# Hybrid decode step in fp32: the new keys' scores of the cached attention on 128 latent rows, between the first two halves of the cached keys; root, squares and scaling of the second norm in another order

## The chip, the cores and the metric

The kernel runs on one core of one Trainium2 chip. The metric is the device time of one execution in microseconds (us); lower is better. The kernel before takes 1409.38 us, the median of three runs (1407.66, 1409.38 and 1411.36 us). The engines of the core work side by side and meet only through semaphores: TensorE (PE, with its weight loads as PEld), VectorE (DVE), ScalarE (ACT), GpSimd (POOL) and SyncE (SP), which issues most of the DMAs.

## The reference, cut to what matters

One decoder layer is applied to a prompt of 1024 tokens and to 8 samples of 8 tokens each, which see 4096 cached positions. The part of the samples' attention that the change touches:

```python
q_lat = einsum('bshd,chd->bshc', q_nope, w_uk)                     # C = 256 latent channels
s_past = (einsum('bshc,btc->bhst', q_lat, lat_past) + einsum('bshr,btr->bhst', q_rope, kr_past)) * SCALE
s_new  = (einsum('bshc,btc->bhst', q_lat, lat) + einsum('bshr,btr->bhst', q_rope, k_rope)) * SCALE
s_new  = where(causal, s_new, NEG_INF)
p = softmax(concatenate([s_past, s_new], -1))                      # over 4096 + 8 keys
o_lat = einsum(p[..., :T], lat_past) + einsum(p[..., T:], lat)
```

and the norm behind the output projection, which feeds the MLP:

```python
x = x + gate1 * (concatenate([pool_out, attn_out], -1) @ w_out)
h2 = rmsnorm(x, g_mlp) * (1.0 + scale2) + shift2                   # x * rsqrt(mean(x*x) + EPS)
x = x + gate2 * (square(relu(h2 @ w_up)) @ w_down)
```

## The kernel before, in words

The order of the work is written out by hand, one instruction list for each engine, with semaphores between them. Activations lie transposed: channels on the 128 partitions, tokens along the free dimension.

**Prompt attention** (from 206 us on). `scores` on PE, `maximum` on DVE, the exponentials on ACT, a scaling on POOL, `turn` and `values` on PE, over 8 heads times 8 tiles of queries. Before the first maximum, DVE adds the two halves (high and low parts) of the 64 sample latents into `latq` (L2251). Here the 256 channels are folded onto 32 partitions, 8 groups of 32 channels side by side, in four instructions of 32 partitions each.

**Cached attention** (399 to 575 us). For each of 8 samples the 4096 keys come in four pages of 1 MB that POOL's gathers fetch (`gather`, L739). A sample is worked on in two halves: `HALVES` is 16. For a half `m`, DVE transposes two pages in blocks of 32 by 32 (`keys_turned`), PE makes the scores (`key_scores(m)`: 64 matmuls with 32 contraction rows and 256 columns, 8 more for the rotary part; each shows as two passes in the trace, for which the row counts stand), DVE copies them from PSUM to a slot of `s_sb` with their maximum (`scores_out(m)`), `maximum5` joins the maxima of both halves and of the new keys, ACT takes the exponentials (L1730), PE transposes them (`turn_probs`) and multiplies them with the pages (`times_latents`). `s_sb` has three slots, and half `m` uses slot `m % 3`.

The 8 new keys of all samples are scored once, in `new_scores` on PE: for each sample 8 matmuls over 32 channels each (`latq` against the latent queries in `qd`), one for the rotary part, and one transpose of the mask at the end. DVE adds the mask and takes the maxima in `new_out` (L2309 to L2312). On PE the order is `key_scores(0)`, `key_scores(1)`, `new_scores()`, then the loop. On DVE it is `scores_out(0)`, `keys_turned(4)`, `rotary_turned(1)`, `keys_turned(5)`, `scores_out(1)`, `new_out()`, `maximum5(0)`, then `keys_turned(6)`.

**Tail** (575 us to the end). The output projection and the MLP are 9 stages of Strassen's products, 28 steps each, numbered `j` from 0; a step is 24 matmuls of 128x272 (L1335). ACT rounds the operands of a step to their high parts (`high(j)`, L1794 and L1771), DVE makes the low part of the activations (`x_low(j)`, L2421), POOL that of the weights. Four steps are a phase, whose results DVE adds into the residual stream `xT` (`kept(phase)`, L2440). The second norm lies between stage 0 and stage 1 and is interleaved with steps 19 to 39, in two halves of the tokens: ACT squares (`squares`, L1828), DVE adds the squares of eight channel tiles (`add_squares`, L2486 to L2492), PE multiplies the sum by ones in the middle of steps 24 and 32 (`step_with_total`, L1360), ACT takes the root of the total (`root`, L1835 and L1836), DVE inverts it (`inverse`, L2497) and scales eight tiles (`scale_h`, L2502), and ACT adds the shift (`shift`, L1843). In `step_with_total` the root frees the two banks for the last 6 matmul groups of the step. At step 27 ACT has `squares(1, 1)`, which waits for the residuals of the samples, ahead of `root(0)`.

## Time and profile before

| | |
|---|---|
| median of the runs | 1409.38 us (1407.66 to 1411.36) |
| the profiled execution | 1408.65 us |
| its span, first to last instruction | 1406.8 us |
| PE busy | 1329.1 us, 94% |
| DVE busy | 1028.5 us, 73% |
| ACT busy | 676.7 us, 48% |
| POOL busy | 436.2 us, 31% |

All times inside the kernel are counted from the start of the span. The profiled execution took 1.85 us more than its span. A busy share says how long an engine had an instruction under way; in a stretch of one kind of work the row for the stretch is of more use than the share of the whole. PEclk is the clock that TensorE was granted, as a share of 2.4 GHz: it has two levels, 1.00 (2.4 GHz) and 0.50 (1.2 GHz), and a value between them is a mixture within the stretch.

### The profile page before, as it was taken

The page shows a single profiled execution, that of the slowest core. Times are in us where ns is not written, and L with a number is a line of the kernel's source. Part 1 is how long each engine was busy: PE and PEld are TensorE (multiplying, and loading weights), DVE is VectorE, ACT ScalarE, POOL GpSimd, SP SyncE. Part 2 cuts the span into 40 slices and gives each one's busy share as a digit, 9 for nine tenths or more (in the row PEclk, how much of TensorE's full clock was granted, in tenths as well). Part 3 has the DMA queues.
Part 4 walks back from the last instruction along what each step waited for, and adds up shares of the span by engine and source line. Part 5 has one row for each costly group of instructions (what it writes and reads, how often), then busy time and mean ns, then how long its engine had stood idle before and what let it go on. Part 6 is the DMA issues. An engine that isn't in the chain of part 4 may idle for free. (4 is left out here: it accounts for less than half of the span.)

```text
span 1406.8 us, 29276 instructions
## 1 busy us (share of the span) xinstructions
PE 1329.1 (94%) x11700; PEld 1202.1 (85%) x11700; DVE 1028.5 (73%) x1725; ACT 676.7 (48%) x1371; POOL 436.2 (31%) x351
## 2 busy tenths in 40 slices
PE   6999989999989999898879999999999999999997
PEld 4899877666766766797879999999999999999996
DVE  4855756565566785698886897859978698786984
ACT  5521555555412332435566634665446744467354
POOL 0032032222231221563345150523405143163320
PEclk9899999999988999999899999999999999999998
DMA  9712133323583776774057374653737456386104
GB/s 348 279 53 62 68 123 107 132 86 111 185 310 136 257 250 210 237 182 121 1 113 165 91 150 120 134 138 76 163 97 152 117 114 155 91 180 121 31 1 127
DMA packets 94417, 196.78 MB, mean 140 GB/s; under 512 B 14375, under 2 KB 21491, under 8 KB 90051
## 3 DMA queue, kind: packets, MB, share of 16 engines
q0 software_dynamic: 29520, 84.94, 26.7%
q1 hardware_dynamic: 63537, 109.89, 23.8%
q8 instruction: 94, 1.54, 0.4%
q14 instruction: 40, 0.33, 0.1%
q10 hardware_dynamic: 1226, 0.08, 0.1%
HBM read 178.86 MB, written 13.79 MB: 137 GB/s over the span
## 5 line engine op out<-in xcount | busy, mean ns | idle before, releaser
L1335 PE MATMUL psa<-x_hi,w_hi 128*128 128x272 f32 x2016 | 589.5, 292 | 24.9 <-DVE xT L2440 8.0
L1335 PE MATMUL psa<-x_hi,w_lo 128*128 128x272 f32 x2016 | 584.8, 290 | 0.0
L1335 PE MATMUL psa<-x_lo,w_hi 128*128 128x272 f32 x2016 | 584.1, 290 | 0.0
L1335 PEld LDWEIGHTS psa<-x_hi,w_hi 128*128 128x128 f32 x2016 | 384.6, 191 | 29.9 <-issue 24.0
L1335 PEld LDWEIGHTS psa<-x_hi,w_lo 128*128 128x128 f32 x2016 | 384.1, 191 | 0.0
L1335 PEld LDWEIGHTS psa<-x_lo,w_hi 128*128 128x128 f32 x2016 | 383.7, 190 | 0.2
L765 POOL TENSOR_TENSOR w_lo<-quarter,w_hi 128x512 fp32r<-128x512 f32 x168 | 260.5, 1559 | 233.4 <-ACT w_hi L1771 233.2
L1771 ACT ACTIVATE w_hi<-quarter 128x512 fp32r<-128x512 f32 x252 | 156.3, 620 | 2.5 <-POOL quarter L752 2.5
L2440 DVE SCALAR_TENSOR_TENSOR xT<-psa,modT,xT 128x272 f32<-128x272 f32 (+1 forms) x280 | 117.4, 476 | 0.0
L1794 ACT ACTIVATE x_hi<-t_sum 128x544 fp32r<-128x544 f32 x72 | 47.6, 661 | 119.7 <-PE psa L1335 96.3
L772 POOL TENSOR_SCALAR prob<-prob,rden 128x128 f32<-128x128 f32 (+3 forms) x64 | 47.6, 745 | 132.9 <-DVE rden L2220 132.5
L1794 ACT ACTIVATE x_hi<-t_tmp 128x544 fp32r<-128x544 f32 x71 | 47.0, 662 | 85.0 <-PE psa L1335 67.0
L1682 ACT ACTIVATE prob<-psa,nmx 128x128 f32<-128x128 f32 (+3 forms) x64 | 47.3, 740 | 70.6 <-DVE nmx L2237 69.9
L2421 DVE TENSOR_TENSOR x_lo<-t_tmp,x_hi 128x544 fp32r<-128x544 f32 x71 | 63.3, 892 | 18.7 <-ACT x_hi L1794 18.6
L2237 DVE TENSOR_REDUCE nmx<-psa 128x1 f32<-128x128 f32 (+3 forms) x64 | 48.2, 754 | 34.7 <-PE psa L1095 34.5
L2421 DVE TENSOR_TENSOR x_lo<-t_sum,x_hi 128x544 fp32r<-128x544 f32 x72 | 61.1, 849 | 14.0 <-ACT x_hi L1794 13.2
L760 POOL DMA_DIRECT2D quarter<-in_w_down x21 | 28.1, 1410 | 139.0 <-DVE w_lo L2424 126.4
L2421 DVE TENSOR_TENSOR x_lo<-h_all,x_hi 128x544 fp32r<-128x544 f32 x48 | 34.8, 724 | 46.3 <-ACT x_hi L1794 46.3
L2421 DVE TENSOR_TENSOR x_lo<-g_all,x_hi 128x544 fp32r<-128x544 f32 x48 | 34.8, 725 | 41.7 <-ACT x_hi L1794 41.5
L1794 ACT ACTIVATE x_hi<-h_all 128x544 fp32r<-128x544 f32 x48 | 31.8, 662 | 60.8 <-PE psa L1335 60.2
L760 POOL DMA_DIRECT2D quarter<-in_w_up x20 | 25.8, 1389 | 107.9 <-DVE w_lo L2424 106.4
L1299 PE MATMUL psa<-page,pT 128*64 128x256 f32 x512 | 59.0, 383 | 0.0
(327 smaller groups left out, 2373.8 us busy)
## 6 DMA issues: line engine op xcount, KB each, us to landing
quarter<-in_w_down POOLq DMA_DIRECT2D x21, 1024.0 KB, 10.0
quarter<-in_w_up SPq DMA_DIRECT2D x20, 1024.0 KB, 5.5
quarter<-in_w_down SPq DMA_DIRECT2D x20, 1024.0 KB, 5.9
quarter<-in_w_up POOLq DMA_DIRECT2D x20, 1024.0 KB, 10.7
wmod<-in_w_mod SPq DMA_DIRECT2D x8, 2048.0 KB, 9.1
wm<-in_w_mod SPq DMA_DIRECT2D x4, 2048.0 KB, 19.4
quarter<-in_w_out SPq DMA_DIRECT2D x5, 1024.0 KB, 8.6
x_scr<-xT SPq DMA_DIRECT2D x1, 4352.0 KB, 19.5
```

The lines of the kernel that those rows point to most:

```text
L760: g.dma_start(quarters[b][:, :, :], w_part(w, PARTS[w][b][n]), accum_op=ALU.add).then_inc(sem(f"added_in{b}"), 16)
L765: g.tensor_tensor(w_lo[j % 4][:, :], w_piece(j), w_hi[j % 4][:, :].bitcast(F32), ALU.subtract).then_inc(sem("w_low"), 1)
L772: g.tensor_scalar(prob[:, i % 3, :n], prob[:, i % 3, :n], rden[:, i % 4:i % 4 + 1], 1.0, ALU.mult, ALU.mult)\
L1299: mm = pe.matmul(bank(2)[64 * h:64 * h + 64, 0:C], pT[:, j % 2, t, h, :], page_buf[PAGE_SLOTS[NPAIR * b + j]][:, 4 * h + t, :], start=(j = ...
L1335: mm = pe.matmul(tail_bank(p, i)[:, 0:HB], a[:, i * P:i * P + P], x[:, HB * p:HB * p + HB], start=(m in OPENS and k == 0 and q == 0), stop ...
L1682: act.activation(prob[:, i % 3, 0:n], psa[:, 2048 + 1024 * (i % 2):2048 + 1024 * (i % 2) + n], ACT.Exp, bias=nmx[:, i % 4:i % 4 + 1], accu ...
L1771: act.activation(w_hi[j % 4][:, :], w_piece(j), ACT.Copy).then_inc(sem("w_high"), 1)
L1794: act.activation(x_hi[j % 4][:, :], x_piece(j), ACT.Copy).then_inc(sem("x_high"), 1)
L2237: v.reduce_max(nmx[:, i % 4:i % 4 + 1], psa[:, 2048 + 1024 * (i % 2):2048 + 1024 * (i % 2) + n], axis=AX_X, negate=True)\
L2421: tt(x_lo[j % 4][:, :], x_piece(j), x_hi[j % 4][:, :].bitcast(F32), ALU.subtract).then_inc(sem("x_low"), 1)
L2440: v.scalar_tensor_tensor(out=xT[:, c, c0:c0 + N], in0=out[:, 0:N], scalar=modT[:, gate, 0:1], in1=xT[:, c, c0:c0 + N], op0=ALU.mult, op1=A ...
```

## The change

In the cached attention, `latq` keeps the latents as they lie, 128 channels on 128 partitions in two groups; one DVE instruction of 128 partitions makes it. `new_scores` multiplies it with `q_f`, the latent queries before they are spread into `qd`: for each sample 2 matmuls over 128 channels in place of 8 over 32. It stands between `key_scores(0)` and `key_scores(1)`. So that `q_f` is still whole at that time, the slots of `s_sb` are rotated (half `m` uses slot `(m + 2) % 3`), and `q_f` and `qsT` are placed closer together.

In the second norm, `root(0)` stands ahead of `squares(1, 1)` on ACT; an activation with Sqrt on one column of `rr` is issued after step 23; the sum of squares is split into `add_pairs` and `add_squares`, the second of which comes one step later for the second group (25 in place of 24); and DVE's `scale_h` of steps 28 to 33 comes before the sums of squares of the same step.

```diff
-    qsT = at("qsT", [DQ, H * TS], F32, X0 + 20992)
-    q_f = at("q_f", [P, CC, 1280], F32, X0 + 17920)
+    qsT = at("qsT", [DQ, H * TS], F32, X0 + 23040)
+    q_f = at("q_f", [P, CC, 768], F32, X0 + 17920)
...
-    latq = at("latq", [RG, CB, TS], F32, H0 + 32768)
+    latq = at("latq", [P, CC, TS], F32, H0 + 32768)
...
             pe.wait_ge(sem("mod_ev"), H + 4)
+            pe.wait_ge(sem("q_f_ev"), 2)
+            pe.wait_ge(sem("latq"), 1)
             for b in range(NB):
                 new = slice(b * NS, b * NS + NS)
-                for c in range(CB):
-                    pe.matmul(bank(3)[0:64, new], wide_queries(c, b, slice(0, RG)), latq[:, c, new],
+                for c in range(CC):
+                    pe.matmul(bank(3)[0:64, new], q_f[:, c, 64 * b:64 * b + 64], latq[:, c, new],
                               start=(c == 0), stop=False)
...
         key_scores(0)
+        new_scores()
         key_scores(1)
-        new_scores()
...
             if j == 23:
                 squares(1, 0, 8 * 5)
+                act.activation(rr[:, 0:1], eps[:, :], ACT.Sqrt)
             if j == 27:
+                root(0)
                 squares(1, 1, 8 * 6, 1)
-                root(0)
...
-        for r in range(4):
-            rows = slice(RG * r, RG * r + RG)
-            tt(latq[:, r:r + 5:4, :], latT_hi[rows, :, TP:T].bitcast(F32), latT_lo[rows, :, TP:T].bitcast(F32), ALU.add)\
-                .then_inc(sem("latq"), 1)
+        tt(latq[:, :, :], latT_hi[:, :, TP:T].bitcast(F32), latT_lo[:, :, TP:T].bitcast(F32), ALU.add).then_inc(sem("latq"), 1)
...
-            v.tensor_scalar(s_sb[:, m % 3, :].rearrange("q (j r k) -> q r j k", r=4, k=RG),
+            v.tensor_scalar(s_sb[:, (m + 2) % 3, :].rearrange("q (j r k) -> q r j k", r=4, k=RG),
...
-        def add_squares(n):
+        def add_pairs(n):
 
             row_half, half = SQUARED[n]
             s = h_all[:, 4 * row_half:4 * row_half + 4, HT * half:HT * half + HT]
             v.wait_ge(sem("n_sq"), n + 1)
             chain(tt(s[:, 0:2, :], s[:, 0:2, :], s[:, 2:4, :], ALU.add))
+
+        def add_squares(n):
+
+            row_half, half = SQUARED[n]
+            s = h_all[:, 4 * row_half:4 * row_half + 4, HT * half:HT * half + HT]
             if n % 2 == 0:
...
             t_begun(j)
+            if 28 <= j < 34:
+                scale_h(0, (6, 7, 0, 1, 2, 3)[j - 28])
             if j in (20, 24, 31, 32, 244, 248):
-                add_squares((20, 24, 31, 32, 244, 248).index(j))
+                add_pairs((20, 24, 31, 32, 244, 248).index(j))
+            if j in (20, 25, 31, 32, 244, 248):
+                add_squares((20, 25, 31, 32, 244, 248).index(j))
             if j == 27:
                 inverse(0)
                 scale_h(0, 4)
                 scale_h(0, 5)
-            if 28 <= j < 34:
-                scale_h(0, (6, 7, 0, 1, 2, 3)[j - 28])
```

The lines of the changed kernel are numbered two to five higher from `new_scores` on. On PE, at the start of the cached attention, stands before (`keys_a` and `keys_b` are the transposed keys of the first and the second half of a sample, L1257 the rotary part, L1281 the first transpose of probabilities; of the eight pairs of L1268 and L1270 one is shown):

```order
L1249 MATMUL psa<-keys_a,qd 64x256 x64
L1257 MATMUL psa<-pkr_177,qr 64x256 x8
L1249 MATMUL psa<-keys_b,qd 64x256 x64
L1257 MATMUL psa<-pkr_177,qr 64x256 x8
L1268 MATMUL psa<-latq,qd 64x8 x8
L1270 MATMUL psa<-krn,qr 64x8
L1271 MATMUL psa<-ident,mask_new 64x8
L1281 MATMUL psa<-ident,s_sb 128x128 x4
```

and now, one of the eight pairs again:

```order
L1249 MATMUL psa<-keys_a,qd 64x256 x64
L1257 MATMUL psa<-pkr_177,qr 64x256 x8
L1270 MATMUL psa<-latq,q_f 64x8 x2
L1272 MATMUL psa<-krn,qr 64x8
L1273 MATMUL psa<-ident,mask_new 64x8
L1249 MATMUL psa<-keys_b,qd 64x256 x64
L1257 MATMUL psa<-pkr_177,qr 64x256 x8
L1283 MATMUL psa<-ident,s_sb 128x128 x4
```

The 25 matmuls of the new keys (73 before) stand ahead of the second half of the cached keys, and the first transpose of probabilities follows that half directly.

On ACT, around the first root of the second norm, stands before (the `x_hi`, `w_hi` rows are the last of step 27 and the first of step 28; `h_all<-xT` are squares, `h_all<-h_all,modT` is a shift):

```order
L1794 ACTIVATE x_hi_204<-cat 128x544 [waits at_ev,o_sum,unit_mm]
L1771 ACTIVATE w_hi_196<-quarter_186 128x512 [waits xin3,unit_mm]
L1828 ACTIVATE h_all<-xT 128x4x544 [waits tok_root,unit_kept]
L1835 ACT_TABLE_LOAD
L1835 ACTIVATE rr<-psa,eps 128x272 [waits n_total]
L1836 ACTIVATE rr<-psa,eps 128x272
L1843 ACTIVATE h_all<-h_all,modT 128x544 [waits n_t]
L1794 ACTIVATE x_hi_201<-h_all 128x544 [waits h_ready,step_mm]
```

and now, with the rows behind step 23 first:

```order
L1830 ACTIVATE h_all<-xT 128x4x544 [waits unit_kept]
L1892 ACT_TABLE_LOAD
L1892 ACTIVATE rr<-eps 128x1
L1796 ACTIVATE x_hi_201<-cat 128x544 [waits at_ev,o_sum,step_mm]
L1796 ACTIVATE x_hi_204<-cat 128x544 [waits at_ev,o_sum,unit_mm]
L1773 ACTIVATE w_hi_196<-quarter_186 128x512 [waits xin3,unit_mm]
L1837 ACTIVATE rr<-psa,eps 128x272 [waits n_total]
L1838 ACTIVATE rr<-psa,eps 128x272
L1830 ACTIVATE h_all<-xT 128x4x544 [waits tok_root,unit_kept]
L1845 ACTIVATE h_all<-h_all,modT 128x544 [waits n_t]
```

The table load has moved from between the squares and the root to behind the squares of step 23, four steps earlier, and the root no longer stands behind the squares that wait for the samples' residuals.

On DVE, at steps 31 to 33, stands before (L2486 to L2492 are the sums of squares, L2502 the scaling, L2421 the low parts):

```order
L2486 TENSOR_TENSOR h_all<-h_all 128x2x544 [waits n_sq]
L2488 TENSOR_TENSOR h_all<-h_all 128x544 [waits dve_chain]
L2502 SCALAR_TENSOR_TENSOR h_all<-xT,A_56,rr 128x544
L2421 TENSOR_TENSOR x_lo_205<-h_all,x_hi_201 128x544 [waits x_high]
L2486 TENSOR_TENSOR h_all<-h_all 128x2x544 [waits n_sq]
L2490 TENSOR_TENSOR h_all<-h_all 128x544 [waits dve_chain]
L2492 TENSOR_TENSOR h_all<-h_all 128x544 [waits dve_chain]
L2502 SCALAR_TENSOR_TENSOR h_all<-xT,A_56,rr 128x544
L2421 TENSOR_TENSOR x_lo_206<-h_all,x_hi_202 128x544 [waits x_high]
```

and now:

```order
L2507 SCALAR_TENSOR_TENSOR h_all<-xT,A_56,rr 128x544
L2486 TENSOR_TENSOR h_all<-h_all 128x2x544 [waits n_sq]
L2493 TENSOR_TENSOR h_all<-h_all 128x544 [waits dve_chain]
L2421 TENSOR_TENSOR x_lo_205<-h_all,x_hi_201 128x544 [waits x_high]
L2507 SCALAR_TENSOR_TENSOR h_all<-xT,A_56,rr 128x544
L2486 TENSOR_TENSOR h_all<-h_all 128x2x544 [waits n_sq]
L2495 TENSOR_TENSOR h_all<-h_all 128x544 [waits dve_chain]
L2497 TENSOR_TENSOR h_all<-h_all 128x544 [waits dve_chain]
L2421 TENSOR_TENSOR x_lo_206<-h_all,x_hi_202 128x544 [waits x_high]
```

The scaling of a tile comes ahead of the two or three sums in its step, and behind the low part of the step, where the sums stood.

## Rows read from the trace of the kernel before

**Rows 1.** Timeline of PE, start of cached attention: start, us, engine, line, op, count, idle before.

```profile
399.31 3.71 PE L1249 MATMUL psa<-keys_a,qd 32*64 32x256 f32 x128
...
406.82 6.65 PE L1249 MATMUL psa<-keys_b,qd 32*64 32x256 f32 x128 [3.37 <-DVE s_sb L2302]
...
413.73 1.04 PE L1268 MATMUL psa<-latq,qd 32*64 32x8 f32 x16
...
430.58 5.03 PE L1249 MATMUL psa<-keys_a,qd 32*64 32x256 f32 x128
```

**Rows 2.** Timeline of DVE and ACT in the same stretch.

```profile
410.04 2.27 DVE L2287 STREAM_TRANSPOSE keys_a<-page 128x2048 f32<-128x2048 f32 x1
...
414.04 1.22 DVE L2302 TENSOR_SCALAR_CACHE_REDUCE s_sb<-psa 128x1024 f32<-128x1024 f32 x1 [1.73 <-PE psa L1257]
...
427.26 0.16 DVE L2309 COPY stat<-psa 64x8 f32<-64x8 f32 x1 [11.99 <-PE psa L1271]
...
428.67 0.72 ACT L1730 ACTIVATE s_sb<-s_sb,stat 128x512 f32<-128x512 f32 x1 [28.64 <-DVE stat L2321]
```

**Rows 3.** Windows: stretch, length, busy PE, PEld, DVE, ACT, POOL, PEclk, DMA, GB/s.

```profile
407.00:408.00 1.00, 1.00 (x24) 0.70 (x31) 1.00 (x1) 0.00 (x0) 0.00 (x0) 0.50 0.99 418
...
417.00:418.00 1.00, 1.00 (x12) 1.00 (x11) 0.00 (x0) 0.00 (x0) 0.00 (x0) 0.50 0.82 291
...
450.00:500.00 50.00, 50.00 (x1042) 35.75 (x1048) 37.77 (x47) 14.41 (x41) 11.69 (x13) 1.00 0.72 251
...
668.00:673.00 5.00, 5.00 (x26) 5.00 (x26) 4.09 (x4) 1.91 (x4) 0.00 (x0) 0.57 0.00 0
...
686.00:693.00 7.00, 6.97 (x56) 6.75 (x54) 6.64 (x7) 3.95 (x7) 3.01 (x2) 1.00 0.00 0
```

**Rows 4.** Instructions of line L1391: durations, first and last start, shape.

```profile
L1391 PE MATMUL psa<-oT,wuv_all x32: 222/222/270, 583.2 to 584.2; 128*64 128x64 f32 x32
```

**Rows 5.** DMA issues from 399 to 405 us: median us to landing.

```profile
page<-in_cache_latent,idx POOLq DMA_INDIRECT x5, 11.6
```

**Rows 6.** Timeline of PE around the second norm.

```profile
658.92 1.16 PE L1360 MATMUL psa<-h_all,ones 128*128 128x272 f32 x4 [1.92 <-DVE xT L2440]
...
666.61 0.59 PE L1335 MATMUL psa<-x_hi,w_hi 128*128 128x272 f32 x1 [4.27 <-ACT rr L1836]
...
680.36 0.36 PE L1335 MATMUL psa<-x_hi,w_hi 128*128 128x272 f32 x1 [1.20 <-DVE xT L2440]
...
696.70 1.70 PE L1360 MATMUL psa<-h_all,ones 128*128 128x272 f32 x3 [3.73 <-ACT g_all L1851]
...
714.66 0.57 PE L1335 MATMUL psa<-x_hi,w_hi 128*128 128x272 f32 x1 [3.40 <-DVE g_all L2450]
```

**Rows 7.** Timeline of ACT around the second norm.

```profile
662.36 2.02 ACT L1828 ACTIVATE h_all<-xT 128x2176 f32<-128x2176 f32 x1 [4.15 <-DVE xT L2461]
664.40 1.28 ACT L1835 ACT_TABLE_LOAD   x1
...
695.90 2.38 ACT L1851 ACTIVATE g_all<-psa 128x272 f32<-128x272 f32 x8
...
700.09 0.47 ACT L1835 ACTIVATE rr<-psa,eps 128x272 f32<-128x272 f32 x1
```

**Rows 8.** Timeline of DVE around the second norm.

```profile
666.59 3.55 DVE L2497 RECIPROCAL rr<-rr 128x544 f32<-128x544 f32 x1 [3.68 <-ACT rr L1836]
...
672.53 0.73 DVE L2421 TENSOR_TENSOR x_lo<-h_all,x_hi 128x544 fp32r<-128x544 f32 x1 [0.87 <-ACT x_hi L1794]
...
679.66 0.21 DVE L2439 TENSOR_TENSOR acc_s<-psa,acc_s 128x64 f32<-128x64 f32 x1
...
693.16 0.78 DVE L2502 SCALAR_TENSOR_TENSOR h_all<-xT,A,rr 128x544 f32<-128x544 f32 x1
```

**Rows 9.** Timeline of DVE and PE before the first maximum of the prompt attention.

```profile
204.47 1.89 DVE L2251 TENSOR_TENSOR latq<-latT_hi,latT_lo 32x128 f32<-32x128 f32 x4
...
207.10 0.44 PE L1093 MATMUL psa<-kT_hi,qT_hi 96*128 96x384 f32 x1 [2.21 <-ACT prob L1682]
```

6 lines of the change are left out of this document (3 added, 3 removed).

## The prediction

> **What bounds the kernel now.** I read the page first. PE is busy for 94% of the span of 1406.8 us, so time can come only from stretches in which PE waits, or in which other engines wait for work of PE's that could be done at another time. The list of PE's waits over the whole span is short, and its entries fall into three places that the change touches. I then read each place in the timeline of PE, and beside it the engine that PE waits for, and last the windows, for the granted clock. The profiled execution took 1408.65 us, 0.73 us less than the median of 1409.38; the sum below is made against it.
>
> First, the start of the cached attention. PE makes the scores of the first half from 399.31 us, then waits 3.37 us for DVE, makes the second half from 406.82 us, and from 413.5 us the scores of the new keys [rows 1]. The reader is to see what DVE does meanwhile: it has copied the second half's scores by 415.3 us (414.04 + 1.22) and then sits idle for 11.99 us, until the mask's transpose, the last matmul of the new keys. The first exponential starts at 428.67 us, with ACT idle for 28.64 us before it [rows 2]. So for some 12 us the kernel hangs on matmuls with 8 columns. Later the cached attention is PE's: from 450 to 500 us PE is busy for all 50 us at the full clock, with the DMA engines at 0.72 [rows 3]. What the start loses or wins is kept to its end.
>
> Second, the second norm. PE waits 4.27 us at 666.61 for the root and 3.73 us at 696.70 for ACT, which had started step 34 late; between them 1.20 us, and behind them 3.40 us for DVE [rows 6].
>
> Third, a small one: PE waits 2.21 us at 207.10 us for the first exponential of the prompt attention, for which DVE's maximum stands behind the four instructions of `latq` [rows 9].
>
> **The first exponential of the cached attention.** Removed from the path are the 73 matmuls of the new keys, two passes each, from 413.5 to 427.2 us. Added ahead of the second half are 25 matmuls: 16 over 128 rows and 8 over 32 rows, 48 passes, and the transpose. The waits that are added are met long before: `q_f`, `latq` and the last modulation are ready when the first half runs. Behind the block on PE's queue stands `key_scores(1)`, which waits anyway for DVE until 406.82 us; PE is free from about 403.46 us. The old pass cost 0.065 us at full clock (1.04 over 16) [rows 1]. A pass with 128 rows and 64 weight columns is not in this place of the trace. The nearest row is L1391, 32 passes of 128x64 in about 1.0 us, 0.033 each [rows 4], but with 64 columns and alternating halves of the array. From above, I bound it by the old pass at the low clock, twice 0.065, so 0.13. I take 0.065, since the new passes share with the old ones that all go to the same 64 output rows and 8 columns. Then the block is 48 x 0.065 + 0.2 = 3.3 us and ends at 406.8 us, just under the cover of the wait. With 0.033 it ends at about 405.3, and nothing changes; with 0.13 it takes 6.5 us, ends at 410.0 and delays the second half by 3.2 us. Some of the tail may already run at the low clock; I charge 0.3 us.
>
> From there the chain is read off: second half as measured, DVE's copy at 414.04 us, 1.22 us, then what stood between DVE's first instruction of `new_out` and the exponential, 428.67 - 427.26 = 1.41 us. That is 416.67 us, 12.0 us earlier than 428.67 [rows 2]. Can DVE do it? Its `keys_turned(5)` ends at 410.04 + 2.27 = 412.31, before 414.04. Are pages there? The next two transposes come right behind the maximum, at 416.7 us in place of 428.7. Their pages were issued between 399 and 405 us and took 11.6 us in the median to land [rows 5], so about 413 us; the later pages are needed only after the third half. All later gathers wait for PE's own progress, so they move with it.
>
> The clock. The second half took 6.65 us for the same 128 passes that took 3.71 us in the first, at a granted clock of 0.50 (1.2 GHz) from 407 us on, behind a wait of 3.37 us; and the clock was at 0.50 again at 417 us, in the midst of the small matmuls [rows 1, 3]. The changed order puts small matmuls into that wait, which the second stretch shows to be no protection: I keep 6.65 us. It also leaves PE without work from about 414 to 417.6 us, so the third half, which took 5.03 us partly at the low clock, may take more of it; between 5.03 and 6.65 I take 0.5 us as the charge. The Trainium skill ("TensorE: Matmul & The Clock Gate", section "HAM oscillation — how this bites in real kernels") says that a long enough wait between bursts of matmuls throttles the array, so that the next burst starts cold; this speaks against a change that takes matmuls out of a stretch in which PE would else be idle, and the trace agrees, with 6.65 against 3.71 us behind 3.37 us of idleness.
>
> Sum of this part: 12.0 - 0.3 - 0.5 = 11.2 us earlier. Bounds: below, with passes of 0.13, 12.0 - 3.2 - 0.5 = 8.3; above, with a clock that stays at 2.4 GHz, the copy can start at 412.31 (DVE is then the late one), which gives 13.7, and the third half takes 3.71 in place of 5.03, 1.3 more: 15.0.
>
> **The second norm.** On ACT the first root stood behind the squares, which wait for the samples' residuals until 662.36 us and take 2.02, and behind the table load of 1.28 us; PE's total was there at about 660.0 us [rows 6, 7]. Now the table load and its dummy (together some 1.5 us) lie behind step 23. What hides them is that ACT is three steps ahead of PE: it had waited for PE before each of steps 25 to 27. DVE gets its sums one step later, so its residuals of the phase begin some 0.65 us later, since the sums (2.4 us) now stand ahead of one low part more; the total is at 660.7 and the root done at 661.6 us, in place of 666.56. PE has 18 passes of 0.125 us to do in between and does not wait. So the 4.27 us go, and the slow clock behind them. But what is late next is DVE: its inverse can begin when the residuals of the samples and one low part are done, about 663.5 us in place of 666.59, and the chain of inverse, scaling, shift, high and low part that ends at 672.53, and the residuals of the next phase at 679.66, are bound to it [rows 8]. They come 3.1 us earlier. PE would be done with steps 24 to 27 at 672.4 us, and waits for those residuals until 677.2 us: the wait at 680.36 grows from 1.20 to about 4.8 us, and 3.1 us are won there. Behind such a wait the clock falls, as behind the 4.27 us: 26 passes in 5.00 us at a clock of 0.57, against 56 in 7.00 us at 1.00 [rows 3]. A passage of 24 passes at the low clock cost 2.5 us (0.23 in place of 0.125 each), and I charge that to the next steps. PE then ends step 31 at about 677.2 + 12.6 + 2.5 = 692.3 us, in place of 693.0.
>
> The second root is won by the other edit. DVE's scaling at 693.16 stood behind 4.8 us of sums; ACT's shift waited for it, and behind that on ACT's queue everything until 695.90, when it could take PE's results, and the root at 700.09 [rows 7, 8]. Now that scaling comes first. ACT can take the results as soon as PE has them, 692.3; then 2.3 us for them, 0.9 for the shift and 1.1 for step 35's high parts: root at 696.5, 3.6 us earlier. The sums are done at about 690.9 and don't hold. PE's wait of 3.73 mostly goes, but the one for DVE at 714.66 grows by as much, since inverse, scaling, the samples' norm and the residual of the phase hang on the root; they come 3.6 us earlier and with them the rest of the tail, which is PE's.
>
> So I take 3.6 us. Bounds: 1.0, if the low clock lasts twice as long (another 2.5 us) and nothing catches up; 6.0, if the clock stays up and only DVE's chain counts (root at 694.3).
>
> **latq.** Four instructions took 1.89 us on the path [rows 9]; one of 128 partitions has as many elements in each partition. The old mean is 0.47 us, and the first of the four, beside a busy POOL, was the longest; at 1.0 us it saves 0.9 us, which is less than the 2.21 us that PE waits there. Bounds 0.3 (the loop behind it absorbs the rest) and 1.6 (only one of the four remains, at some 0.3).
>
> **Sum.** 11.2 + 3.6 + 0.9 = 15.7 us, so 1408.65 - 15.7 = 1393.0 us. The bounds together: 8.3 + 1.0 + 0.3 = 9.6, 1399.1 us; 15.0 + 6.0 + 1.6 = 22.6, 1386.1 us.
>
> **Rivals.** (a) The clock stays at 2.4 GHz through the second half, since PE then has no idle stretch there, as it had: 15.0 + 3.6 + 0.9 gives 1389.2 us. For it: the wait of 3.37 us is filled. Against: 0.50 at 417 us under small matmuls. 15 in 100. (b) The new passes are dear (0.13) or the clock falls under them, and the second half starts 3 us late: 8.3 in place of 11.2, 1395.9 us. 12 in 100. (c) The norm gives nothing: DVE, busy through, and the low clock behind the grown wait eat it all; 1408.65 - 12.1 = 1396.6 us. For it: both waits only move from ACT to DVE in my own reckoning. Against: ACT had nothing else to do while it waited for the scaling that now comes 4.8 us earlier. 10 in 100. (d) The other side: the low clock, once there at 414 us, stays through the cached attention. Each half would cost 2.9 us more (6.65 - 3.71), so from 6 slow halves on it outweighs the 15.7 us, and with all 14 that remain it is 41 us: 1434 us. For it: the start of this stage is where the clock falls, and the new order leaves PE idle there for longer at a stretch. Against: at 450 to 500 us it was at 1.00 after a worse start. 2 in 100. (e) The change doesn't do what it says, because pages or DVE's transposes hold the first exponential back to where it was: then only 4.5 us remain, 1404.2 us. Against: landing times and 412.31 above. 3 in 100.
>
> **How the numbers follow.** The forecast has 58 in 100 and lies at 1393.0 us; its own range is 1390 to 1396. I can tell from no change what is off by more than 0.3%, 4.2 us. (a), (b), (c) and (e) all are faster by more than that; (e) is near its edge, and half of it may count as the same. The range from 1386 to 1400 us holds the bounds and all but (d), (e) and a little. Faster: 95 in 100; same 3; slower 2.
>
> **What would show it.** In the changed profile: the new keys' matmuls between the two halves, ended before 407 us; DVE's wait of 11.99 us gone, and ACT's first exponential of the stage at 416 to 417.5 us, less 0.9; the 6.65 us of the second half still there, or 3.71 for (a); no table load at the root; PE's wait for the root gone, and a wait for DVE's residuals of nearly 5 us in its place; the wait at 696.70 under 1.5 us and the one for the eight sums of phase 8 longer than 3.40. Wrong would be a first exponential later than 420 us, a DVE that waits for pages behind it, a new wait of PE in the cached attention's first sample, or a second root that has moved by less than 1 us against PE's step 23.

## The result, and the profile after

The changed kernel takes 1396.73 us in the median of five runs (1392.19 to 1398.32), the kernel before 1407.66 us beside it (1405.13 to 1411.36). The ratio is 0.9927 with a 95% interval of 0.9906 to 0.9948: faster, by 10.9 us. The forecast was 1393.0 us, the range 1386 to 1400, and the gain that was forecast 15.7 us.

The profiled execution took 1396.94 us (before: 1408.65), its span is 1395.1 us (1406.8), PE is busy for 1321.8 us (1329.1). PE at the start of the cached attention, to be laid beside [rows 1]:

```profile
398.60 3.71 PE L1249 MATMUL psa<-keys_a,qd 32*64 32x256 f32 x128
...
402.81 0.40 PE L1270 MATMUL psa<-latq,q_f 128*64 128x8 f32 x4
...
407.09 0.19 PE L1273 MATMUL psa<-ident,mask_new 8*64 8x8 f32 x1
407.21 5.39 PE L1249 MATMUL psa<-keys_b,qd 32*64 32x256 f32 x128
...
416.57 0.66 PE L1283 MATMUL psa<-ident,s_sb 128*128 128x128 f32 x4 [3.53 <-ACT s_sb L1732]
```

DVE and ACT there, beside [rows 2]:

```profile
409.72 2.27 DVE L2287 STREAM_TRANSPOSE keys_a<-page 128x2048 f32<-128x2048 f32 x1
413.15 1.23 DVE L2302 TENSOR_SCALAR_CACHE_REDUCE s_sb<-psa 128x1024 f32<-128x1024 f32 x1 [1.16 <-PE psa L1257]
...
414.30 0.15 DVE L2309 COPY stat<-psa 64x8 f32<-64x8 f32 x1
```

ACT, its first exponential of the stage:

```profile
415.70 0.72 ACT L1732 ACTIVATE s_sb<-s_sb,stat 128x512 f32<-128x512 f32 x1 [16.38 <-DVE stat L2321]
```

The new keys' block now fills PE's wait between the halves, from 402.81 to 407.21 us. DVE's 11.99 us of idleness [rows 2] are gone, and the first exponential comes at 415.70 us, 12.97 us earlier, or 12.3 counted from the first half of each kernel. The windows of this stretch, beside [rows 3], have the clock in the column ahead of the last two: it stays at 1.00 under the block of the new keys and falls to 0.50 just behind it, under the second half.

```profile
401.00:406.00 5.00, 5.00 (x103) 3.95 (x84) 4.94 (x5) 0.00 (x0) 2.94 (x4) 1.00 1.01 413
...
408.00:411.00 3.00, 3.00 (x71) 2.24 (x63) 3.00 (x3) 0.00 (x0) 0.00 (x0) 0.50 1.03 431
...
418.00:421.00 3.00, 3.00 (x72) 2.20 (x62) 2.20 (x2) 1.52 (x5) 0.00 (x0) 0.52 0.06 19
```

PE at the second norm, beside [rows 6]: the wait for the first root is gone, the one ahead of the total has grown from 1.92 to 4.50 us, the one for the residuals from 1.20 to 2.99, and the 3.73 us ahead of the second total are no longer there.

```profile
650.43 2.15 PE L1362 MATMUL psa<-h_all,ones 128*128 128x272 f32 x4 [4.50 <-DVE xT L2440]
...
668.12 0.57 PE L1337 MATMUL psa<-x_hi,w_hi 128*128 128x272 f32 x1 [2.99 <-DVE xT L2440]
...
686.92 0.39 PE L1337 MATMUL psa<-x_hi,w_hi 128*128 128x272 f32 x1 [0.71 <-ACT rr L1838]
...
700.59 0.36 PE L1337 MATMUL psa<-x_hi,w_hi 128*128 128x272 f32 x1 [3.66 <-DVE g_all L2450]
```

ACT behind step 23 and at both roots, beside [rows 7]:

```profile
636.26 2.02 ACT L1830 ACTIVATE h_all<-xT 128x2176 f32<-128x2176 f32 x1 [1.85 <-DVE xT L2440]
638.31 1.28 ACT L1892 ACT_TABLE_LOAD   x1
639.60 0.20 ACT L1892 ACTIVATE rr<-eps 128x1 f32<-128x1 f32 x1
639.71 0.64 ACT L1796 ACTIVATE x_hi<-cat 128x544 fp32r<-128x544 f32 x1
...
652.62 0.49 ACT L1837 ACTIVATE rr<-psa,eps 128x272 f32<-128x272 f32 x1 [5.47 <-PE psa L1362]
...
686.03 0.46 ACT L1837 ACTIVATE rr<-psa,eps 128x272 f32<-128x272 f32 x1
```

DVE from step 24's low part to the residuals of the phase (L2437) in the kernel before:

```profile
649.93 0.73 DVE L2421 TENSOR_TENSOR x_lo<-cat,x_hi 128x544 fp32r<-128x544 f32 x1 [2.00 <-ACT x_hi L1794]
...
655.38 2.45 DVE L2421 TENSOR_TENSOR x_lo<-cat,x_hi 128x544 fp32r<-128x544 f32 x2
657.75 0.21 DVE L2437 COPY acc_s<-psa 128x64 f32<-128x64 f32 x1
```

and in the changed kernel, to the first inverse:

```profile
640.38 0.72 DVE L2421 TENSOR_TENSOR x_lo<-cat,x_hi 128x544 fp32r<-128x544 f32 x1 [3.52 <-ACT x_hi L1796]
641.03 2.39 DVE L2486 TENSOR_TENSOR h_all<-h_all 128x1088 f32<-128x1088 f32 x1
643.45 1.70 DVE L2421 TENSOR_TENSOR x_lo<-cat,x_hi 128x544 fp32r<-128x544 f32 x1
645.07 1.80 DVE L2495 TENSOR_TENSOR h_all<-h_all 128x544 f32<-128x544 f32 x1
...
647.55 1.78 DVE L2421 TENSOR_TENSOR x_lo<-cat,x_hi 128x544 fp32r<-128x544 f32 x1
649.26 0.21 DVE L2437 COPY acc_s<-psa 128x64 f32<-128x64 f32 x1
...
654.33 3.55 DVE L2502 RECIPROCAL rr<-rr 128x544 f32<-128x544 f32 x1
```

DVE waits 3.52 us at 640.38 for ACT, which is behind the table load: the load has become the thing that is late.

Between them the low parts of steps 25 and 26 take 1.70 and 1.78 us, where the kernel before had 2.45 us for the two together.

For the experiments I use four distances, in us, read from the timelines of every profiled kernel: from the first half of the cached attention to its third (A), from its fifth to its thirteenth (B), and in the tail from ACT's start of step 20 to that of step 36 (C) and from there to step 48 (D). The time is the median against the kernel before on the same chip.

| kernel | A | B | C | D | time, against before | interval of the ratio |
|---|---|---|---|---|---|---|
| before | 31.3 | 75.44 | 73.7 | 40.2 | | |
| changed | 18.6 | 76.97 | 70.7 | 41.9 | -10.9 | 0.9906 to 0.9948 |
| e1 attention part | 18.9 | 78.68 | 73.7 | 41.5 | -8.0 | 0.9922 to 0.9966 |
| e2 norm part | 26.7 | 77.49 | 70.6 | 40.5 | -4.1 | 0.9956 to 0.9990 |
| e3 changed again | 18.9 | 77.83 | 70.7 | 42.0 | -12.3 | 0.9885 to 0.9932 |
| e4 Sqrt ahead | 19.7 | 81.86 | 68.0 | 40.4 | -12.7 | 0.9884 to 0.9934 |
| e5 place only | 25.5 | 75.44 | 73.7 | 41.4 | -4.2 | 0.9953 to 0.9986 |
| e6 128 rows and `latq` | 23.7 | 78.57 | 73.7 | 40.2 | -4.7 | 0.9936 to 0.9973 |
| e7 scaling only | 31.5 | 75.44 | 71.8 | 40.2 | -2.4 | 0.9963 to 0.9999 |
| e8 root only | 31.3 | 75.44 | 72.5 | 41.9 | -1.3 | 0.9984 to 1.0012 |
| e9 changed, 48 more | 19.9 | 75.44 | 70.6 | 40.5 | -10.7 | 0.9897 to 0.9952 |
| e10 before, 16 more | 31.4 | 79.29 | 73.8 | 41.7 | +3.4 | 1.0003 to 1.0036 |
| e11 wait filled | 22.8 | 75.45 | 70.6 | 41.8 | -9.1 | 0.9908 to 0.9957 |
| e12 Sqrt ahead, wait filled | 19.6 | 77.30 | 68.1 | 42.0 | -15.4 | 0.9857 to 0.9904 |

One of e8's twelve runs took 1833.91 us at a mean granted clock of 0.649 and is left out of e8's time and interval. The other medians have 2 to 4 us to either side, by their intervals, and e8's gain isn't clear of the noise. C repeats to 0.15 us among traces with the same order in the norm, and verdicts on the norm rest on it. A and B don't repeat as well: the changed order has 18.6 to 19.7 in A and 77.0 to 81.9 in B (e1, e3, e4 and the changed kernel).

The four distances leave out both ends. From the prompt attention's first tile (PE's stop of 0.89 us at 203.8 us before, at 205.9 in the changed kernel) to the first half it is 191.4 to 197.0 us in the fourteen traces, with one stretch of low clock where it is under 193 and three where it is over 195. From step 48 to the end it is 654.0 to 657.6 us. So two profiled executions can differ by some 5 us for reasons that no edit here touches.

### The profile page after: what moved, and what is told of

It is laid out like the page before. It is cut to its first block and busy times, and to the rows that moved or that the text cites. A ratio compares the mean times of both kernels' runs of the same rounds, so it can differ in the third digit from the quotient of the medians.

```text
span 1395.1 us, 29084 instructions
## 1 busy us (share of the span) xinstructions
PE 1321.8 (95%) x11604; PEld 1197.8 (86%) x11604; DVE 1028.7 (74%) x1722; ACT 677.0 (49%) x1372; POOL 436.4 (31%) x351
## 3 DMA queue, kind: packets, MB, share of 16 engines
q0 software_dynamic: 29520, 84.94, 26.7%
## 5 line engine op out<-in xcount | busy, mean ns | idle before, releaser
L765 POOL TENSOR_TENSOR w_lo<-quarter,w_hi 128x512 fp32r<-128x512 f32 x168 | 260.3, 1558 | 233.3 <-ACT w_hi L1773 233.2
L2421 DVE TENSOR_TENSOR x_lo<-t_tmp,x_hi 128x544 fp32r<-128x544 f32 x71 | 62.2, 876 | 19.3 <-ACT x_hi L1796 19.1
L2421 DVE TENSOR_TENSOR x_lo<-t_sum,x_hi 128x544 fp32r<-128x544 f32 x72 | 59.1, 821 | 16.0 <-ACT x_hi L1796 15.2
L2421 DVE TENSOR_TENSOR x_lo<-h_all,x_hi 128x544 fp32r<-128x544 f32 x48 | 36.9, 768 | 43.6 <-ACT x_hi L1796 43.6
L2421 DVE TENSOR_TENSOR x_lo<-g_all,x_hi 128x544 fp32r<-128x544 f32 x48 | 34.7, 722 | 41.7 <-ACT x_hi L1796 41.3
## 6 DMA issues: line engine op xcount, KB each, us to landing
wm<-in_w_mod SPq DMA_DIRECT2D x4, 2048.0 KB, 19.7
```

What stands on the lines that cost most here:

```text
L765: g.tensor_tensor(w_lo[j % 4][:, :], w_piece(j), w_hi[j % 4][:, :].bitcast(F32), ALU.subtract).then_inc(sem("w_low"), 1)
L2421: tt(x_lo[j % 4][:, :], x_piece(j), x_hi[j % 4][:, :].bitcast(F32), ALU.subtract).then_inc(sem("x_low"), 1)
```

## The experiments

### The two parts

**e1**, the attention part with `latq`; the norm's hunks undone (against the changed kernel; ACT's are shown, DVE's cut):

```diff
-                act.activation(rr[:, 0:1], eps[:, :], ACT.Sqrt)
             if j == 27:
+                squares(1, 1, 8 * 6, 1)
                 root(0)
-                squares(1, 1, 8 * 6, 1)
...
```

> The kernel before with the attention part of the change alone (new keys on 128 latent rows, between the two halves, and latq in one instruction); the second norm as before. My theory, that the two parts add up and each keeps its gain: 12 to 12.5 us faster than the kernel before (11.6 from the cached attention, 0.9 to 1.2 from latq), so a ratio near 0.991; the tail is entered about 12 us earlier, and the first exponential of the cached attention comes at about 416 us. The rival, that what is won in the norm is taken back by the low clock behind each longer wait, wants all of the changed kernel's 11 us from here as well, so both theories agree on this kernel and differ on its distance to the changed one: 3 us for mine, under 1 us for the rival.

Measured: 8.0 us faster, in place of 12 to 12.5. A fell by 12.4 us as expected, and B rose by 3.2: something new is lost within the stage. One trace doesn't give the median, though: the profiled execution is the fastest of e1's seven (1393.77 us), with these 3.2 us in it.

**e2**, the kernel before with the norm's hunks alone.

> The kernel before with the second norm's part alone. My theory: 3 us faster than the kernel before, with the root of the second half done 3 us earlier against step 23 and the rest of the tail as much earlier. The rival, that the low clock behind the grown waits gives it back: 0 to 1 us faster, with the root 3 us earlier but step 44 less than 1 us earlier against step 23.

Measured: 4.1 us faster. C fell by 3.1 us and D, which holds whatever is given back behind the norm, is as before within 0.3. Its A of 26.7 is a find of its own: with the order of before, the clock fell only at 414 us and not at 406, and the start cost 4.6 us less. The second half, to be laid beside the 6.65 us of [rows 1]:

```profile
405.51 3.71 PE L1249 MATMUL psa<-keys_b,qd 32*64 32x256 f32 x128 [3.23 <-DVE s_sb L2303]
```

**e3**, the changed kernel again.

> The changed kernel once more, to stand on the same chip as its two parts: 11 to 13 us faster than the kernel before. By my theory it lies 3 us under the kernel with the attention part alone, by the rival less than 1 us. Its profile tells what repeats: if the clock falls again at 708 and at 722 us, in the steps behind the norm, the loss of 1.8 us there belongs to the order; if it does not, it was chance. The same for the 2.6 us of low clock behind the wait at the tail's start.

Measured: 12.3 us faster, 4.3 under e1, and the two parts add up (8.0 and 4.1). The rival, that the norm's gain is given back, falls: the medians alone, with their 3 us to either side, would hardly settle it, but e2's interval leaves out its 0 to 1 us, and C keeps its 3.0 us with D no longer in e2 than before (40.5 and 40.2). The low clock at 708 and 722 us repeated here (D 42.0), which by the expectation would have tied the loss to the order. It isn't: e9 has the same order and 40.5, and e1, e5, e8 and e10, with the second norm as before or half of it, have 41.4 to 41.9. The windows 708:711 and 722:725 of e9:

```profile
708.00:711.00 3.00, 3.00 (x24) 2.97 (x24) 2.20 (x4) 1.76 (x3) 1.71 (x1) 1.00 0.02 8
722.00:725.00 3.00, 3.00 (x27) 3.00 (x26) 3.00 (x4) 2.64 (x8) 1.51 (x2) 1.00 1.12 206
```

The changed kernel:

```profile
708.00:711.00 3.00, 3.00 (x17) 3.00 (x16) 2.20 (x4) 1.16 (x3) 1.40 (x1) 0.54 0.19 57
722.00:725.00 3.00, 3.00 (x15) 3.00 (x14) 3.00 (x4) 1.63 (x4) 1.51 (x2) 0.50 1.13 208
```

What decides on it stays open; it came in eight of the fourteen traces.

### The attention part taken apart

**e5**, the place alone, still on 32 rows:

```diff
         key_scores(0)
+        new_scores()
         key_scores(1)
-        new_scores()
```

> The kernel before with only the place of the new keys' scores changed: between the two halves, still on 32 rows. 144 passes of 0.065 us and the transpose are 9.5 us; PE is free for them at 403.5 and DVE is ready at 406.8, so the second half starts at about 413 us, 6 late, and the first exponential comes at 420 to 422 us, 6 to 8 us earlier than in the kernel before's profile (428.67). If the clock falls under the small matmuls the block takes up to 19 us and nothing is won. My theory, that the place brings more than the width: 4 to 7 us faster in the medians. The rival, that the width is what counts (72 fewer dear matmuls on the path): under 3 us faster.

**e6**, the attention part with the block left behind the second half, whose copy then waits for it (against the changed kernel; the norm's hunks are undone too). It has `latq` in one instruction as well, which e5 hasn't:

```diff
         key_scores(0)
+        key_scores(1)
         new_scores()
-        key_scores(1)
...
+            if m == 1:
+                v.wait_ge(sem("sn_mm"), 1)
```

> The attention part with 128 rows, but the block left behind the second half (whose copy now waits for it, since the queries' room is the copy's). 25 matmuls of some 4.4 us, at the low clock up to 8, come behind 413.5 us, then copy and maximum: first exponential at 420 to 424 us, 5 to 9 us earlier than in the kernel before's profile. My theory of the width: 73 matmuls to 25 takes two thirds of the 13.7 us off the path, 4 to 7 us in the medians. The rival (place counts): under 3 us. If both this and the kernel with the place alone win 4 us or more, they are two ways to the same wait, and the two together cannot add up, since DVE's and PE's own work is the end that is left.

The first exponential came at 423.19 us in e5 and at 417.55 in e6, 24.0 and 21.8 us behind the first half of each; it is 29.4 in the kernel before (428.67 - 399.31) and 17.1 in the changed one. So the place alone brings 5.3 us, the width alone 7.6, both 12.3. In the medians they are alike (4.2 and 4.7): e6 loses 3.1 us in B, e5 none, and e6's has some 0.9 us of `latq` in it. Both halves of the change were wanted, and the rival that one of them does it all falls. So does my theory that the place brings more than the width. And what I had expected of two wins of 4 us or more, that the two together cannot add up, was wrong: 5.3 and 7.6 are 12.9, and both together bring 12.3. Under the 32-row matmuls of e5 the clock fell at 408 us with PE busy throughout, as it did at 416 us in the kernel before.

### The norm taken apart

**e7**, only `scale_h` ahead of the sums.

> The kernel before with one edit, the scaling of steps 28 to 33 ahead of the sums of squares. My theory, from the prediction: this edit alone brings the second root 2.5 to 3.5 us earlier against step 23, with the first root as before, and 2 to 3 us of time. The rival, that the second root hangs on DVE's work as a whole (the first inverse is not earlier here): under 1 us at the second root.

**e8**, the other edits of the norm.

> The kernel before with the other edits of the norm (the first root ahead of the squares, the Sqrt behind step 23, the sums split), the scaling left behind the sums. My theory, from the two profiles: PE's wait for the first root (4.3 us) goes, and 3 us stand before the phase of the samples' residuals in its place; first inverse 1.2 us earlier, step 28 1.2 us earlier, and 1 us or less of time. The prediction's own reckoning had 3.1 us for this edit; step 28 at 3 us earlier would bear it out.

Measured on C: 1.9 us for the scaling, 1.2 for the root and its company; together 3.1, which is what both give. The medians say less: -2.4 for e7, with an interval that just leaves out 1, and nothing clear for e8, whose trace also has the low clock in D. The first inverse of e8 comes 1.2 us earlier against step 20, as my second theory had it, and not 3.1 as the prediction had. e7's second root comes 1.9 us earlier against step 20, under the 2.5 that I had given and over the rival's 1; with both edits it is 3.0, so part of what the prediction put down to the scaling hangs on the earlier inverse.

**e4**, the Sqrt and its table load ahead of the squares of step 23:

```diff
             if j == 23:
+                act.activation(rr[:, 0:1], eps[:, :], ACT.Sqrt)
                 squares(1, 0, 8 * 5)
-                act.activation(rr[:, 0:1], eps[:, :], ACT.Sqrt)
```

> The changed kernel with the one-column Sqrt, and the table load that it brings, issued ahead of the squares of step 23 and not behind them. The changed kernel's profile showed DVE 1.5 us late with the low part of step 24, since ACT's high part stood behind the table load; ahead of the squares ACT had waited 1.85 us for the residuals, which would hide it. My theory: x_low(24) comes 1.3 to 1.5 us earlier, the residuals of the phase and the first root with it, and the kernel is 0.5 to 1.5 us faster than the changed one. The rival, that DVE's sums beside POOL's work are what made the residuals late and the table load only filled the time: no difference in the residuals and none in the time.

Measured on C: 68.0 in place of 70.7, so 2.7 us more, and 2.6 in e12, where the same edit stands. ACT in e12:

```profile
635.34 1.28 ACT L1893 ACT_TABLE_LOAD   x1
...
637.21 2.03 ACT L1832 ACTIVATE h_all<-xT 128x2176 f32<-128x2176 f32 x1 [0.38 <-DVE xT L2442]
639.14 0.64 ACT L1798 ACTIVATE x_hi<-cat 128x544 fp32r<-128x544 f32 x1
```

PE in e12:

```profile
648.80 0.93 PE L1364 MATMUL psa<-h_all,ones 128*128 128x272 f32 x3 [1.90 <-DVE xT L2442]
...
666.48 0.57 PE L1339 MATMUL psa<-x_hi,w_hi 128*128 128x272 f32 x1 [4.49 <-DVE xT L2442]
```

The load now fills ACT's wait for the residuals, of which 0.38 us are left. PE's wait ahead of the total is back at 1.90 us, the inverse comes 3.8 us earlier against step 20 than in the kernel before (1.2 in the changed one), and the wait for the residuals is 4.49 us, where the prediction had 4.8. The low part of step 24 comes 1.5 us earlier, as expected, but the residuals 2.6 us, which is more than it claimed. The other 1.1 us are what the rival named, DVE beside POOL, and the load had brought them too. POOL's low parts of the weights (L765) from step 24 on, in the changed kernel, where ACT's late high parts reach POOL in a bunch:

```profile
640.96 5.33 POOL L765 TENSOR_TENSOR w_lo<-quarter,w_hi 128x512 fp32r<-128x512 f32 x3 [3.97 <-ACT w_hi L1773]
647.22 1.53 POOL L765 TENSOR_TENSOR w_lo<-quarter,w_hi 128x512 fp32r<-128x512 f32 x1 [0.93 <-ACT w_hi L1773]
```

and in e4:

```profile
645.41 1.30 POOL L765 TENSOR_TENSOR w_lo<-quarter,w_hi 128x512 fp32r<-128x512 f32 x1 [2.45 <-ACT w_hi L1773]
647.20 1.82 POOL L765 TENSOR_TENSOR w_lo<-quarter,w_hi 128x512 fp32r<-128x512 f32 x1 [0.48 <-ACT w_hi L1773]
650.19 1.28 POOL L765 TENSOR_TENSOR w_lo<-quarter,w_hi 128x512 fp32r<-128x512 f32 x1 [1.17 <-ACT w_hi L1773]
```

A DVE instruction of 128x544 that starts while one of these is under way takes mostly 1.7 to 1.8 us in place of 0.72. Between step 24's low part and the residuals there are three such (1.70, 1.80 and 1.78 us, shown above) in the changed kernel, and two in e4 (1.70 and 1.78). Over the whole tail of the kernel before, 23 of DVE's 250 low parts are long; 21 of the 23 started under an instruction of POOL's, and of the 116 with no such instruction beside them none is long. (Nine more began under one and were short, six of them within 0.12 us of its start.)

The median of e4 is only 0.4 us under e3's, so the 2.7 us are shown in C and not in the time. e4's trace lost 6.4 us in B, e3's 2.4; whether that holds for the other executions no trace tells.

### The stops in the cached attention

Here PE stops between two of its instructions without waiting for another engine. Its list of waits from 440 to 516 us has 1.4, 0.9 and 0.5 us of that in e1, at the same three lines as in e4 (group, us in total, times, longest):

```profile
PE psa L1283 <- issue: 2.5, 1, 2.5
PE psa L1301 <- issue: 1.5, 1, 1.5
PE psa L1314 <- issue: 0.5, 1, 0.5
```

The same list is empty for the kernel before. "issue" names no engine and no transfer. The changed kernel has the same three places with 0.2, 0.7 and 0.2 us. All five kernels with the 25 matmuls and nothing added had them (the third is 0.1 us in e3 and e6). Of the five with the 73, e2 had one there, 1.42 us at 515.6, just behind the stretch that the next expectation speaks of; the other four had none.

**e9**, the changed kernel with matmuls that nobody reads, at PE's start:

```diff
+        for _ in range(48):
+            pe.matmul(bank(7)[0:64, 0:8], ident[0:32, 0:64], ident[0:32, 0:8], start=True, stop=True)
```

> The changed kernel with 48 small matmuls (32 rows, 8 columns, never read) at PE's very start, where it waits for its first load. So far PE stopped two to three times between 455 and 507 us with nothing that the profile names as the cause (issue), for 1.1 to 4.5 us together, in all five kernels that have 25 matmuls for the new keys, and not in the five that have 73, the one with the moved place among them. Theory A: it is the place in PE's instruction stream at which the next block of instructions is fetched; with 48 matmuls added ahead, every later instruction stands where it stood in the kernel before, and these stops go (sum under 0.5 us between 440 and 510 us). Theory B: the stage is shorter by the new keys' block, so that the pages' transfers meet it otherwise; the stops stay, 1 us or more. The third half of the stage starts 12 to 13 us earlier against the first than in the profile of before in either case. Time by A: 1 to 3 us under the changed kernel, less up to 2 us for the added matmuls.

**e10**, the kernel before with 16 of them.

> The kernel before with 16 such matmuls at PE's start. If a block holds as many instructions as 64 matmuls of this kind make, 16 more shift the stream to the same phase as 48 fewer. Theory A: stops of PE without a named cause appear in the cached attention, in the halves 5 to 9, 1 us or more in sum, where the kernel before has none, and it is 0 to 4 us slower. Theory B: none there, and the same time within 0.1%.

The stops came out as theory A has it in both. In e9 B is 75.44 us, to the hundredth that of the kernel before, and the list of waits is empty. In e10 B is 79.29, and these stops are there:

```profile
492.33 0.49 PE L1283 MATMUL psa<-ident,s_sb 128*128 128x128 f32 x3 [2.02 <-issue]
...
512.53 1.73 PE L1301 MATMUL psa<-page,pT 128*64 128x256 f32 x14 [0.49 <-issue]
```

So where PE stops comes from where its instruction stream stands and not from what the change does in time: 16 unread matmuls made the kernel before 3.4 us slower (0.4 to 5.1 by the interval), and brought stops at the lines that have them in the changed kernel. The stream doesn't tell how long a stop is: e1, e3, e4, e6 and the changed kernel have the same one there, and their stop at L1283 has 1.4, 1.0, 2.5, 2.1 and 0.2 us; nor whether there is one, since e2 has the stream of the kernel before. In the transfers of e11 from 440 to 510 us the instruction queue has 11 packets of 16 KB each (0.18 MB), for all engines, beside pages that take 72.8% of the DMA engines' time:

```profile
q0 software_dynamic: 2612, 17.47, 72.8%
q8 instruction: 11, 0.18, 1.1%
```

The Trainium skill ("Runtime: NRT & Kernel Launch", section "Instruction fetch mechanics") says that an engine's instructions come in blocks of 256, fetched ahead, with the cost of a boundary mostly hidden. A matmul of these shows here as two passes, each with a weight load (PE and PEld both count x11604), so as four instructions: 16 matmuls more and 48 fewer differ by 64 matmuls or 256 instructions, and that both bring the stops at the same lines agrees with such a block. A count agrees as well. If all of PE's records are numbered from the start of a trace, weight loads and sequencer's included, each of the 23 stops for "issue" of over 0.2 us between 399 and 575 us in the fourteen traces stands at 193 or 194 behind a multiple of 256, those of the padded kernels too. Some 25 such places lie in this stage, and at most three of a trace have a stop, so "mostly hidden" agrees too; where it isn't hidden, it cost up to 2.5 us. From 206 to 395 us and from 600 us on some 58 more of these places are passed in each trace, and none has a stop of even 0.1 us. All but the first few of POOL's gathers of pages (354 to 542 us in the kernel before) are issued in this stage. That a block comes late because of them is argued, not shown.

The gain of e9 didn't reach its median (-10.7, against -12.3 for e3): its first half of the cached attention starts 2.5 us later than e3's, and the matmuls at the start may themselves be paid for. So the expectation on the time (1 to 3 us under the changed kernel) isn't borne out.

### The low clock behind PE's wait

**e11**, 40 small matmuls at PE's start, and in the wait for the first exponential:

```diff
+        for _ in range(16):
+            pe.transpose(bank(0)[:, 0:P], ident[:, :], ident[:, :])
         for m in range(2, HALVES):
```

> The changed kernel with 40 of the small matmuls at PE's start and 16 transposes of 128x128, never read, behind the second half of the cached keys, in PE's wait of 3.53 us for the first exponential. It asks what the low clock behind that wait costs. My theory: the transposes take 2.6 us of it at the full and up to 5 at the low clock; if the clock is up by the third half, that takes 3.71 us in place of 5.40, up to 1.7 us. The rival: the clock is down since 408 us while PE was busy all the time, so filling the wait does not bring it back: third half 5 us or more, and the transposes that outlast the wait make it start up to 1.5 us later.

PE in e11, from its second half of the cached keys on:

```profile
410.38 5.90 PE L1251 MATMUL psa<-keys_b,qd 32*64 32x256 f32 x128
...
416.64 1.97 PE L1324 MATMUL psa<-ident 128*128 128x128 f32 x16
420.27 0.66 PE L1285 MATMUL psa<-ident,s_sb 128*128 128x128 f32 x4 [1.66 <-ACT s_sb L1736]
420.86 3.71 PE L1251 MATMUL psa<-keys_a,qd 32*64 32x256 f32 x128
```

The third half took 3.71 us, and 4.77 to 5.85 in all the other thirteen traces. It is 5.40 in e12, where the wait holds small 32-row matmuls and 1.40 us of it are left. The clock stayed at 1.00 behind the transposes and fell at 416 us behind the small ones, in one trace each. But nothing was gained in the median: PE stopped for 1.23 us (issue) in the rotary part ahead of the new keys' block, most of the block ran at the low clock, and the second half started 3.7 us later against the first than in the changed kernel. That filling the wait can be turned into time isn't shown.

### A kernel under both

**e12**, e4 with 16 small matmuls in the wait of 3.5 us.

> A try at a kernel better than both: the Sqrt ahead of the squares of step 23, and 16 small matmuls (32 rows, 8 columns, never read) in PE's wait of 3.5 us for the first exponential of the cached attention, where they take 2.1 us at the full clock and 3.7 us at the low one. They shift the stream of instructions behind them by a quarter of a block against the changed kernel, and not ahead of them, where shifting by three quarters at PE's start brought new stops of 3.4 us together (1.88 at 186, 0.89 at 207, 0.66 at 396 us). The theory of the blocks says that the stops between 455 and 507 us move or change, not whether they go at this shift: if they go, 1 to 2.5 us faster than the changed kernel; if they only move, no more than 1 us. The rival, that the stops belong to the pages' transfers, leaves them where they were, 1 to 4 us together.

Measured: 1390.92 us (1386.45 to 1395.21), 15.4 us under the kernel before and 3.1 more than e3 had gained on its chip; the two intervals overlap a little, so that it is faster than e3 or e4 isn't shown. The stops moved: 1.14 us at 459.67 in a scores' matmul (L1249) and 0.71 at 536.67, and none at the three places of the changed kernel, so B is 77.30 where e4 had 81.86. The rival, that they belong to the pages' transfers and stay where they were, falls again. One thing in the expectation was wrong: the stops of 1.88, 0.89 and 0.66 us before the cached attention weren't brought by e9's matmuls. The kernel before has them too (1.92 us at 183.2, 0.89 at 203.8, 0.67 at 396.2), and so has every other, at the same lines whatever was added ahead.

## Why the prediction was right, and where it wasn't

**The range and the sign** held; the time is 3.7 us over the forecast and just outside of its own 1390 to 1396. The gain is 10.9 us in place of 15.7. In the two profiles the gain is 11.7: the way to the first half gives 0.7 (`latq` and chance), from there to the tail's first step 11.6, the norm (C) 3.0; and two falls of the clock in the tail take 1.3 and 1.8 back, and what lies behind step 48 another 0.6.

**The attention part** was forecast at 11.2 us, and is 11.6 in the profile (from first half to the tail's first step). The step "12.0 us" is the 12.3 of the trace. The block cost 4.4 us in place of 3.3: two matmuls of 128 rows and one of 32 take 0.535 us, from start to start some 0.083 for a pass of 128 rows and 0.10 for one of 32. Counted in this way the old pass cost 0.056 (0.90 us over 16), the 0.065 of the sum having the last pass's end in it. It therefore outlasted the cover of the wait: the second half starts 8.6 us behind the first, in place of 7.5. Rival (a) came in part: the clock held up to 408 us, and the second half took 5.4 us in place of 6.65. The two errors cancel, which is luck. What the part is worth on average is less than one trace says, 8.0 us in e1's median. From the first half to the tail's first step the changed kernel, e1, e3 and e4 take 165.4 to 171.4 us (168.4 in the mean), the kernel before, e2, e7 and e8 173.8 to 177.8 (176.4), which is 8.0 us too. The distances name two reasons: the stops of 1.5 to 6.4 us in B that the shorter stream brought (e1, e3, e4, the changed kernel), and a start that is sometimes 4.6 us shorter in the old order (e2). Neither was among the terms or the rivals; this is the step that the sum lacked. The changed kernel's own profile is the best of its four.

**latq** was right: one instruction of 0.99 us in place of 1.89, PE's wait 1.32 in place of 2.21; 0.9 us, and 1.2 by the fifth tile. No run has this edit alone, and at the end of the prompt attention it can't be told from the falls of the clock there.

**The norm** was forecast at 3.6 us and gave 3.0 by step 36. The sum is close, its terms are not. The step that failed is "What hides them is that ACT is three steps ahead of PE". ACT was ahead of PE but not of DVE, which needs the high part of step 24 at once; `x_low(24)` came 1.5 us late. The second miss is DVE's time: the low parts of steps 25 and 26 took 1.0 us more than before, since POOL's work came in a bunch beside them (e4). The residuals of the phase were 2.6 us late against step 20 and not 0.65, so the inverse came 1.2 us earlier and not 3.1. The 0.65 itself was a misreading: the same sums and low parts stand ahead of the residuals in both orders, and in e4 the residuals aren't late at all. e4 and e12, with the load where it is hidden, have 3.8 us, which is 3.1 and that 0.65. The second edit's term, 3.6 at the second root, measured 3.0.

**The price of the low clock** behind grown waits was rightly charged at 665 to 674 us (a mean clock of 0.63 there), and there is more of it that the sum didn't have: 1.3 us or more behind the wait at 582 us, which came in eleven of the fourteen traces, those of e5, e6, e7 and e10 among them, but not in the one the sum was made against; and 1.8 behind 708 us, which came in eight. Rival (b) came in part elsewhere: in e4, e9, e11 and e12 the clock fell under the block, and the second half starts 9.4 to 12.3 us behind the first. Rivals (c) to (e) are out: the norm gives its 3 us (e2), the stage runs at the full clock from 421 us on, and the pages were there.

## What to carry to other kernels

Small work that stands on the path can be moved into a wait that its engine has anyway, and can be made shorter, and each of the two is worth a run of its own: here 5.3 and 7.6 us alone, 12.3 together. Before a table load is moved, ask who reads the next results on that queue, not only whether the bound engine waits; ahead of an instruction that waits anyway it cost nothing, one place later 1.5 us on DVE's chain directly, 1.1 more by way of POOL, and 2.7 in the end. And whoever removes or adds instructions moves everything behind them against the fetch of instructions: where PE stops for "issue", a few unread matmuls tell whether the stop belongs to the work (as at 183, 204 and 396 us) or to its place in the stream.

## What was not expected of the hardware

- The stops for "issue" in the cached attention depend on the instruction count ahead of them, with 256 records as the period: 75.44 or 75.45 us for eight halves in six of the fourteen traces, up to 81.86 in the others.
- The clock can fall to 1.2 GHz while PE is busy without a pause (0.50 at 417 us before, [rows 3]; from 408 us in e5, under 32-row matmuls of 8 columns). That 128 rows hold it up better isn't shown: in the changed kernel it fell 5.1 us behind the start of the block, in e5 5.3, and in e4, e9, e11 and e12 it fell within the block of 128-row matmuls, where their batches of four passes grew from 0.40 to 0.59 us.
- A DVE instruction of 0.72 us takes 1.70 to 1.82 us where it starts under one of POOL's low parts; in the changed kernel three within 6 us, after ACT had let POOL's work bunch up.
